# Moving the decode tile of a fused encoder step from the first run of tiles into the second

## The chip, the cores and the metric

The kernel runs on one core of one Trainium2 chip. The metric is the device time of one execution in microseconds (us), and the number quoted is the median of several executions. Kernel and data are float32 throughout.

## The reference

There are 1024 prompt rows and 32 decode ("sample") rows with 160 keys of their own, each of 1024 channels.

```python
h = rmsnorm(x); z = h @ w_in                       # latents, diff q/k/v, memory q
o_a = latent attention, 8 heads, chunk-causal      # keys up to the tile's own end
o_b = differential attention, 8 heads, two maps    # then a per-head rmsnorm
o_m = attention into 256 memory tokens, 4 heads
merged = g_a*(o_a @ w_br_a) + g_b*(o_b @ w_br_b) + g_m*(o_m @ w_br_m)   # gates = sigmoid(h @ w_gate)
x = x + merged @ w_o
h2 = rmsnorm(x)
sc = (h2 @ peer_wq) . subkeys                      # 8 heads, two halves of 128 keys
idx, g = top 16 of the 256 pair sums, softmax      # per row and head, of 16384 experts
y = rmsnorm(x + sum(g * gelu(peer_u[idx] . h2) * peer_v[idx]))
```

## The kernel before

The 1056 rows are nine tiles of 128 rows (tile 8, `SAMPLE`, has 32 real rows). `RUNS` groups them into three spans, and every span passes through the dense stages inputs, attend, merge, out and score (span 0 has a memory stage too) in this order. A `Span` has `nt` tiles, `width = 128*nt` and `n` real columns: 288, 384 and 384. In inputs the sample tile is worked on as a full tile; in merge it adds only its 32 columns; in out it is one more row tile; in attend it adds 20 jobs (8 latent, 8 differential, 4 memory).

Beside the dense stages runs the expert stream. It is one long list of steps, one for each group of 128 rows and one expert rank: 64 groups for the prompt tiles (eight heads each) and 2 for the sample tile, 16 steps each, 1056 in all. In step k GpSimd issues an indirect gather of 128 rows of `peer_u` (512 KB) and, 48 steps later (`V_LAG`), one of 128 rows of `peer_v`. VectorE makes the dot product (L1894), and TensorE adds up the weighted v rows, four steps in one "quad" of 16 matmuls (L2060). Eight buffers (`SLOTS_G`) stand for each of the two tables; a gather waits until its buffer's last reader is done (L628, L637). The order of the groups is `ORDER`, the order of tiles in `RUNS`, so the experts of a span can start only when its first scores are stored.

Every engine's program is one list in which dense work and steps are interleaved by `weave` after a plan (L531): each dense tick gets a number of steps that must come before it. The plan's costs are written down in `ticks` (L513). For span i > 0 the score stage begins at step `first = PRELUDE + 16*FIRST[place] - 24`, which is 270 for span 1 and 654 for span 2; its end is due 88 steps later.

Span 0 uses two turn banks and two output banks of PSUM in attend, spans 1 and 2 one of each (L1204). `score_sp` starts the loads of the next span's inputs. SBUF regions of the stages lie over one another. The first gate weights (`DF_w`, 1 MB) and branch weights (`DF_w_br`, 0.5 MB) of merge have a region that is free during attend, and are loaded there (L1260), before the merge stage is opened. `D_hT` is loaded when the attend tiles under it are out of use (L1261).

```python
1260  self.load_merge(eng, sp, 0, 0)
1261  eng.wait_ge(self.c_weighed, self.c_job0[i] + (PAIRS - 1) * o.n + o.last[m["under_hT"]] + 1)
1262  eng.dma_start(self.D[i]["hT"][:, :, :], ...).then_inc(self.d_h, 16)
```

The per-head norm of the differential output is done once per head pair, by a few VectorE instructions over all tiles of the span at once (`square_o`, `norm_o`).

Of the kernel before, what the change touches and what calls it, by code (L numbers as in the profile page):

```python
# [16 lines left out]
P = 128  # L17
# [61 lines left out]
RUNS = ((0, 1, SAMPLE), (2, 3, 4), (5, 6, 7))  # L79
# [145 lines left out]
class Kernel:  # L225
# [8 lines left out]
    def memory(self):  # L234
# [32 lines left out]
        for sp in SPANS:  # L267
            above_hT = 0
            if sp.i:
                above_hT = self.top + DC * sp.width  # L270
                with ExitStack() as ctx:
                    self.A.append(self.inputs_memory(ctx, sp, sb))
            with ExitStack() as outer:
                first = sb(outer, f"DF_w{sp.i}", [P, DC, 2 * P]), sb(outer, f"DF_w_br{sp.i}", [P, 4, 2 * P])
                with ExitStack() as ctx:
                    self.pad(ctx, f"C_over_hT{sp.i}", above_hT, sb)
                    self.C.append(self.attend_memory(ctx, sp, sb))
                    above_attend = self.top
                with ExitStack() as ctx:
                    h2T = sb(ctx, f"h2T{sp.i}", [P, DC, sp.n])  # L280
                    self.F.append(self.score_memory(ctx, sp, sb, first))
                with ExitStack() as ctx:
                    fits = 2 if above_hT - self.top >= 2 * sp.n else 0
                    gate = [sb(ctx, f"D_gate{sp.i}_{k}", [P, sp.n]) for k in range(fits)]
                    self.pad(ctx, f"D_over_hT{sp.i}", above_hT, sb)
                    hT = sb(ctx, f"D_hT{sp.i}", [P, DC, sp.n]) if sp.i else None
                    mergedT = sb(ctx, f"mergedT{sp.i}", [P, DC, sp.n])
                    with ExitStack() as inner:
                        self.D.append(self.merge_memory(inner, sp, sb, first, above_attend, hT, gate))
# [59 lines left out]
    def attend_memory(self, ctx, sp, sb):  # L349
# [16 lines left out]
        m["o_sq"] = sb(ctx, f"C_o_sq{i}", [P, nt * 2, VD])  # L366
# [5 lines left out]
    def merge_memory(self, ctx, sp, sb, first, above_attend, hT, gate):  # L372
        m, i = {}, sp.i
        m["w_gate"] = [first[0]] + [sb(ctx, f"D_w_gate{i}_{b}", [P, DC, 2 * P]) for b in range(1, BRANCHES)]
        m["w_br"] = [first[1]] + [sb(ctx, f"D_w_br{i}_{b}", [P, 4, 2 * P]) for b in range(1, BRANCHES)]
        m["gate"] = gate or [sb(ctx, f"D_gate{i}_{k}", [P, sp.n]) for k in range(2)]
        m["part"], m["acc"] = sb(ctx, f"D_part{i}", [P, sp.n]), [sb(ctx, f"D_acc{i}_{k}", [P, sp.n]) for k in range(2)]
        m["w_o_at"] = self.top
        m["w_o"] = [sb(ctx, f"DE_w_o{i}_{c}", [P, D]) for c in range(W_O_HEAD if sp.n <= W_O_EARLY else 0)]
        self.pad(ctx, f"D_below_oT{i}", above_attend, sb)  # L380
        m["oT"] = sb(ctx, f"CD_oT{i}", [P, BRANCHES * 4, sp.n])
        m["hT"] = hT or sb(ctx, f"D_hT{i}", [P, DC, sp.n])
        return m
# [50 lines left out]
    def semaphores(self):  # L434
# [35 lines left out]
        self.d_h, self.d_w = sem("d_h"), [sem(f"d_w{b}") for b in range(BRANCHES)]  # L470
# [756 lines left out]
    def attend_sp(self, eng, sp):  # L1227
# [32 lines left out]
        self.load_merge(eng, sp, 0, 0)  # L1260
# [116 lines left out]
    def attend_act(self, act, sp):  # L1377
# [69 lines left out]
    def attend_dve(self, dve, sp):  # L1447
# [37 lines left out]
        o_sq, o_rs = m["o_sq"], m["o_rs"]  # L1485

        def square_o(g):
            dve.wait_ge(self.c_taken, self.c_job0[i] + g * o.n + o.last["diff"] + 1)
            dve.tensor_tensor(o_sq[:, :, :], heads_view, heads_view, ALU.mult)
            dve.drain()  # L1490
            dve.tensor_reduce(o_rs[:, :], o_sq[:, :, :], AX, ALU.add)
            dve.drain()
            dve.tensor_scalar(m["o_ms"][:, :], o_rs[:, :], 1.0 / VD, EPS, ALU.mult, ALU.add).then_inc(self.c_squares, 1)

        def norm_o(g):
# [3 lines left out]
            n = 2 * nt  # L1499
# [37 lines left out]
    def load_merge(self, eng, sp, g, b):  # L1537
        m, a, cols = self.D[sp.i], self.a, slice(2 * P * g, 2 * P * (g + 1))
        if g:
            eng.wait_ge(self.d_projected, D_UNITS * sp.i + UNITS * (g - 1) + 2 * b + 2)  # L1540
        w = a["w_gate"][:, b * D:(b + 1) * D].rearrange("(c p) n -> p c n", p=P)
        eng.dma_start(m["w_gate"][b][:, :, :], w[:, :, cols]).then_inc(self.d_w[b], 16)
        w = a[("w_br_a", "w_br_b", "w_br_m")[b]].rearrange("(c p) n -> p c n", p=P)
        eng.dma_start(m["w_br"][b][:, :, :], w[:, :, cols]).then_inc(self.d_w[b], 16)

    def merge_pe(self, pe, sp):
        m, i, n = self.D[sp.i], sp.i, sp.n
        pe.wait_ge(self.d_h, 16 * (i + 1))
        for unit in range(D_UNITS):
# [4 lines left out]
            if par == 0:  # L1554
                pe.wait_ge(self.d_w[b], 32 * (DC // 2 * i + g + 1))
# [610 lines left out]
```

## Time and profile before

| what | value |
|---|---|
| median of 3 executions | 4224.04 us (4218.73 to 4224.42) |
| the profiled execution | 4218.74 us, its span 4217.0 us |
| TensorE busy | 2788.6 us, 66% |
| VectorE busy | 2351.8 us, 56% |
| GpSimd busy (issuing gathers) | 2385.6 us, 57% |
| ScalarE busy | 840.4 us, 20% |
| data moved | 1376.70 MB, of which the gathers 1107.43 MB |
| first gather issued | 599.4 us |

The busy shares are means over stages with different limits. The first 599 us hold no expert work; from 3210 us on there is nothing but expert work. The stretch between holds both.

### The profile page before, as it was taken

The numbers are of one execution on the slowest core, as the hardware profiler recorded it, in microseconds if no ns is written. First come the engines' busy times: TensorE is split into PE (matmuls) and PEld (weight loads), VectorE is DVE, ScalarE is ACT, GpSimd is POOL, SyncE is SP. The second block draws the span as 40 slices with busy tenths as digits, with TensorE's granted clock in tenths as the row PEclk, the third lists the DMA queues.
The fourth block names the chain that finished last, engine by engine and source line by source line (L and its number), as shares of the span: only waits on it lengthen the run. The fifth ranks groups of instructions, "written<-read, shape, count | busy, mean of one in ns | idle before, by whom it ended". The sixth has DMA issues, their size and how long they took to land.

```text
span 4217.0 us, 38861 instructions
## 1 busy us (share of the span) xinstructions
PE 2788.6 (66%) x12071; PEld 1470.6 (35%) x12071; DVE 2351.8 (56%) x6012; ACT 840.4 (20%) x1881; POOL 2385.6 (57%) x2148
## 2 busy tenths in 40 slices
PE   7979987877779974558677778987454333333234
PEld 4657755543445431234444444443121000000000
DVE  1133145567865545656387776644566666656650
ACT  1243011224431111112143342111011000000000
POOL 1000013557766637756376676654777777777774
PEclk9968998977779997879887778998686555555556
DMA  6334366999999989989899999997999999999997
GB/s 223 109 95 132 123 244 240 334 340 375 367 369 385 379 337 365 389 308 390 319 362 345 368 387 381 377 357 290 366 393 377 386 376 347 384 375 372 360 374 258
DMA packets 542876, 1376.70 MB, mean 326 GB/s; under 512 B 50672, under 2 KB 248880, under 8 KB 542672
## 3 DMA queue, kind: packets, MB, share of 16 engines
q0 software_dynamic: 304128, 1107.43, 69.5%
q1 hardware_dynamic: 223328, 244.23, 17.5%
q10 hardware_dynamic: 15216, 22.56, 1.7%
q8 instruction: 99, 1.62, 0.2%
q14 instruction: 105, 0.86, 0.1%
HBM read 1320.44 MB, written 53.59 MB: 326 GB/s over the span
## 4 chain that ended last, share of the span: by engine, by line
POOL 29%; PE 28%; DMA 15%; issue 12%; DVE 10%; DVEq 2%; ACT 2%; SPq 1%; ACTq 0%; PEldq 0%; POOLq 0%; PEld 0%
POOL G_v_rows L659 15%; POOL G_u_rows L659 14%; DMA G_v_rows<-in_peer_v,G_idxT 6%; PE scores L808 6%; PE scores L1560 6%; PE y_sum L2060 4%; DVE G_u_rows L1894 3%; PE scores L1564 3%; PE scores L1749 3%; DMA scratch_dkT<-A_dkT 2%; DMA G_u_rows<-in_peer_u,G_idx 2%; DMA A_w_in<-in_w_in 1%; PE scores L1305 1%; PE scores L1646 1%; DMA F_skT<-scratch_skT 1%
## 5 line engine op out<-in xcount | busy, mean ns | idle before, releaser
L659 POOL DMA_INDIRECT G_u_rows<-in_peer_u,G_idx x1056 | 1193.0, 1130 | 733.2 <-issue 310.7
L659 POOL DMA_INDIRECT G_v_rows<-in_peer_v,G_idxT x1056 | 1178.1, 1116 | 715.5 <-PE y_sum L2060 397.8
L1894 DVE CUSTOM_DVE_ANT_0 G_u_rows<-G_u_rows,G_h 128x1024 f32<-128x1024 f32 x1056 | 1274.4, 1221 | 516.3 <-DMA G_u_rows<-in_peer_u,G_idx 495.9
L2060 PE MATMUL y_sum<-G_v_rows,G_zw 128*32 128x512 f32 x4224 | 766.2, 862 | 973.2 <-DMA G_v_rows<-in_peer_v,G_idxT 969.6
L2060 PEld LDWEIGHTS y_sum<-G_v_rows,G_zw 128*32 128x32 f32 x4224 | 151.7, 138 | 1465.1 <-issue 1462.2
L808 PE MATMUL scores<-A_w_in,A_hT 128*128 128x256 f32 (+2 forms) x864 | 224.0, 420 | 38.9 <-DMA A_w_in<-in_w_in 31.6
L1560 PE MATMUL scores<-D_hT,D_w_gate 128*128 128x384 f32 (+1 forms) x768 | 239.1, 465 | 0.0
L621 POOL MEMSET G_zw<- 128x1024 f32 x2 | 1.9, 964 | 359.9 <-SPq L589 359.9
L808 PEld LDWEIGHTS scores<-A_w_in,A_hT 128*128 128x128 f32 x864 | 170.4, 200 | 91.0 <-DMA A_w_in<-in_w_in 32.8
L1560 PEld LDWEIGHTS scores<-D_hT,D_w_gate 128*128 128x128 f32 x768 | 144.9, 191 | 96.8 <-issue 21.5
L1323 PE MATMUL turn<-ident,C_probs 128*128 128x128 f32 x635 | 135.6, 330 | 59.8 <-ACT C_pT L1404 45.9
L1794 DVE COPY F_sc<-scores 128x256 f32<-128x256 f32 (+1 forms) x72 | 29.3, 422 | 212.2 <-PE scores L1760 212.1
L2017 ACT ACTIVATE G_gelus<-G_dots 128x16 f32<-128x16 f32 x66 | 14.2, 216 | 660.3 <-DVEq L1898 659.9
L1391 ACT ACTIVATE C_probs<-C_probs,C_ntop 128x128 f32<-128x128 f32 (+5 forms) x144 | 104.8, 729 | 198.7 <-DVEq L1465 198.5
L1593 DVE TENSOR_TENSOR D_part<-D_gate,scores 128x384 f32<-128x384 f32 (+1 forms) x48 | 25.0, 520 | 212.4 <-ACT D_gate L1579 212.1
L1323 PEld LDWEIGHTS turn<-ident,C_probs 128*128 128x128 f32 x635 | 86.3, 171 | 152.9 <-ACT C_pT L1404 78.0
L808 PE MATMUL scores<-A_hT,A_w_in 128*128 128x384 f32 x384 | 133.7, 503 | 8.9 <-issue 8.9
L1305 PE MATMUL scores<-C_k_diff,C_q_diff 32*128 32x512 f32 (+4 forms) x416 | 108.2, 629 | 38.2 <-DVE C_ntop L1462 31.6
L1749 PE MATMUL scores<-h2T,F_w_q 128*128 128x384 f32 (+1 forms) x384 | 123.7, 481 | 14.6 <-DMA F_skT<-scratch_skT 14.6
L1404 ACT ACTIVATE C_pT<-turn 128x512 f32<-128x512 f32 (+3 forms) x216 | 102.7, 475 | 144.3 <-PE turn L1323 143.8
L1749 PE MATMUL scores<-h2T,DF_w 128*128 128x384 f32 (+1 forms) x384 | 127.9, 492 | 1.0 <-issue 0.7
L1305 PE MATMUL scores<-C_k_mla,C_q_mla 104*128 104x512 f32 (+4 forms) x208 | 98.6, 594 | 44.7 <-SPq L589 32.1
(278 smaller groups left out, 3859.4 us busy)
## 6 DMA issues: line engine op xcount, KB each, us to landing
A_w_in<-in_w_in SPq DMA_DIRECT2D x24, 1024.0 KB, 10.1
D_w_gate<-in_w_gate SPq DMA_DIRECT2D x24, 1024.0 KB, 16.3
G_u_rows<-in_peer_u,G_idx POOLq DMA_INDIRECT x1056, 7.7
G_v_rows<-in_peer_v,G_idxT POOLq DMA_INDIRECT x1056, 7.4
DF_w<-in_w_gate SPq DMA_DIRECT2D x12, 1024.0 KB, 21.3
DF_w<-in_peer_wq SPq DMA_DIRECT2D x12, 1024.0 KB, 9.7
F_w_q<-in_peer_wq SPq DMA_DIRECT2D x12, 1024.0 KB, 7.4
G_sc<-scratch_sc ACTq DMA_DIRECT2D x66, 128.0 KB, 6.0
```

The costliest lines, as they stand in the source:

```text
L659: pool.indirect_dma_start(out=buf[:, :], out_offset=None, in_=table, in_offset=bass.IndirectOffsetOnAxis(ap=rows, axis=0)).then_inc(signal ...
L808: last = pe.matmul(self.ps_m[n % 4][:, 0:width], lhs[c], rhs[c], start=(c == 0), stop=(c == len(lhs) - 1))
L1305: last = pe.matmul(self.ps_s[(slot + k) % 2][:, c:c + n], lhs, rhs, start=True, stop=True)
L1323: last = pe.transpose(ps_t[at % banks][0:w, b - c:b - c + P], probs[:, b:b + w], ident[:, :])
L1391: act.activation(probs[:, 0:keys], src[:, 0:keys], ACT.Exp, bias=m["ntop"][:, col:col + 1], scale=-1.0 if kind == "diff" else 1.0, accum_o ...
L1404: last = act.activation(m["pT"][j % 2][:, c:c + full], src[:, 0:full], ACT.Copy)
L1560: pe.matmul(gates[:, 0:n], m["w_gate"][b][:, c, block], m["hT"][:, c, :], start=(c == 0), stop=(c == DC - 1))
L1564: last = pe.matmul(branch[:, 0:n], m["w_br"][b][:, c, block], m["oT"][:, 4 * b + c, :], start=(c == 0), stop=(c == 3))
L1646: last = pe.matmul(self.ps_s[t % 2][0:r, 512 * half:512 * half + 512], mergedT[:, c, t * P:t * P + r], m["w_o"][c][:, 512 * half:512 * hal ...
L1749: last = pe.matmul(self.ps_m[k % 2][:, 0:n], w[:, c, j * P:(j + 1) * P], m["h2T"][:, c, :], start=(c == 0), stop=(c == DC - 1))
L1894: dve.tensor_tensor_reduce(out=self.u_rows[slot][:, :], in0=self.u_rows[slot][:, :], in1=self.h2[t % 2][:, :], scale=1.0, scalar=0.0, op0= ...
L2060: last = pe.matmul(self.ps_y[32 * c:32 * (c + 1), cols], self.zw[b % 2][:, lo:lo + 32], self.v_rows[(4 * quad + c) % SLOTS_G][:, cols], st ...
```

## The change

The tile runs become (0, 1), (2, 3, 4, SAMPLE), (5, 6, 7). The spans have 256, 416 and 384 columns. The expert groups of the sample tile come sixth in `ORDER` and no longer third. From the plan's arithmetic the score stage of span 1 begins at step 238 and no longer at 270, that of span 2 stays at 654.

To make 416 columns fit, memory is laid out anew: `w_br[0]` leaves the region that is free during attend; its load (`load_branch`) now stands behind the opening of the merge stage, and TensorE waits for it on a semaphore of its own, behind the gate products. The buffer `o_sq` is gone, so square and norm are done head by head. The memory branch's output `oT_mem` lies in a low region. Out may place x1 and h2 under the early `w_o` rows.

```diff
-RUNS = ((0, 1, SAMPLE), (2, 3, 4), (5, 6, 7))
+RUNS = ((0, 1), (2, 3, 4, SAMPLE), (5, 6, 7))
...
-                first = sb(outer, f"DF_w{sp.i}", [P, DC, 2 * P]), sb(outer, f"DF_w_br{sp.i}", [P, 4, 2 * P])
+                first = sb(outer, f"DF_w{sp.i}", [P, DC, 2 * P]), sb(outer, f"F_skT{sp.i}_0", [P, 2, P])
+                low = max(above_hT, self.top + PAIRS * sp.n)
...
-        m["o_sq"] = sb(ctx, f"C_o_sq{i}", [P, nt * 2, VD])
...
-        m["oT"] = sb(ctx, f"CD_oT{i}", [P, BRANCHES * 4, sp.n])
+        m["oT"] = {k: sb(ctx, f"CD_oT_{k}{i}", [P, PAIRS, sp.n]) for k in ("mla", "diff")}
+        m["oT"]["mem"] = oT_mem
...
-        self.load_merge(eng, sp, 0, 0)
+        self.load_gate(eng, sp, 0, 0)
...
         def square_o(g):
             dve.wait_ge(self.c_taken, self.c_job0[i] + g * o.n + o.last["diff"] + 1)
-            dve.tensor_tensor(o_sq[:, :, :], heads_view, heads_view, ALU.mult)
-            dve.drain()
-            dve.tensor_reduce(o_rs[:, :], o_sq[:, :, :], AX, ALU.add)
-            dve.drain()
-            dve.tensor_scalar(m["o_ms"][:, :], o_rs[:, :], 1.0 / VD, EPS, ALU.mult, ALU.add).then_inc(self.c_squares, 1)
+            for k in range(2 * nt):
+                half, lo = divmod(VD * k, sp.n // P * P)
+                junk = m["oT"][("diff", "mla")[half]][:, g, lo:lo + VD]
+                dve.tensor_tensor_reduce(out=junk, in0=heads_view[:, k, :], in1=heads_view[:, k, :], scale=1.0 / VD, scalar=EPS,
+                                         op0=ALU.mult, op1=ALU.add, accum_out=m["o_ms"][:, k:k + 1])
+            dve.drain().then_inc(self.c_squares, 1)
...
-            dve.tensor_tensor(o_sq[:, :, :], heads_view, o_rs[:, :].unsqueeze(2).to_broadcast([P, n, VD]), ALU.mult)
-            dve.drain()
-            dve.tensor_tensor(heads_view, o_sq[:, :, :], self.g_o[:, :].unsqueeze(1).to_broadcast([P, n, VD]), ALU.mult).then_inc(self.c_normed, 1)
+            for k in range(2 * nt):
+                last = dve.scalar_tensor_tensor(out=heads_view[:, k, :], in0=heads_view[:, k, :], scalar=o_rs[:, k:k + 1], in1=self.g_o[:, :],
+                                                op0=ALU.mult, op1=ALU.mult)
+            last.then_inc(self.c_normed, 1)
...
         for g in range(DC // 2):
             for b in range(BRANCHES):
                 if g or b:
-                    self.load_merge(eng, sp, g, b)
+                    self.load_gate(eng, sp, g, b)
+                self.load_branch(eng, sp, g, b)
...
+            if par == 0:
+                pe.wait_ge(self.d_w_br[b], 16 * (DC // 2 * i + g + 1))
             for c in range(4):
```

## Rows read from the trace of the kernel before

**Rows 1.** Windows by stage: us, busy PE, PEld, DVE, ACT, POOL (count), clock, DMA, GB/s.

```profile
18.00:187.00 169.00, 150.35 (x582) 104.81 (x580) 23.97 (x82) 33.75 (x69) 0.00 (x0) 0.95 0.55 174
231.00:374.00 143.00, 118.00 (x516) 88.50 (x516) 61.53 (x264) 86.91 (x328) 0.00 (x0) 0.63 0.28 83
374.00:513.00 139.00, 138.78 (x572) 108.79 (x573) 17.30 (x38) 12.81 (x25) 1.85 (x2) 1.00 0.42 137
...
653.00:887.00 234.00, 175.39 (x715) 114.94 (x715) 126.54 (x349) 47.11 (x95) 103.41 (x89) 0.89 0.86 302
887.00:1235.00 348.00, 259.55 (x1332) 139.71 (x1332) 284.18 (x762) 149.81 (x377) 246.37 (x217) 0.75 0.98 363
1235.00:1466.00 231.00, 222.28 (x832) 116.21 (x832) 129.16 (x318) 38.69 (x60) 143.85 (x128) 0.98 1.03 380
1466.00:1562.00 96.00, 71.73 (x244) 32.58 (x244) 44.84 (x102) 11.58 (x22) 41.01 (x40) 0.87 0.86 332
1562.00:1836.00 274.00, 150.59 (x649) 67.25 (x650) 167.48 (x410) 29.18 (x54) 200.24 (x166) 0.77 1.00 373
1836.00:2085.00 249.00, 183.84 (x797) 112.23 (x795) 114.79 (x324) 45.72 (x91) 123.88 (x116) 0.88 0.93 345
2085.00:2586.00 501.00, 377.10 (x2068) 210.32 (x2068) 402.66 (x966) 201.30 (x428) 346.92 (x312) 0.79 0.98 361
2586.00:2815.00 229.00, 214.88 (x804) 112.09 (x808) 127.68 (x310) 40.59 (x62) 140.29 (x127) 0.97 1.02 379
...
3210.00:4117.00 907.00, 285.23 (x1264) 53.99 (x1264) 559.17 (x1377) 71.92 (x135) 705.22 (x633) 0.56 0.99 372
```

**Rows 2.** The same windows of line L1894 alone (two instructions for each step).

```profile
653.00:887.00 234.00, 68.37 (x114) 0.89 0.86 302
887.00:1235.00 348.00, 135.63 (x222) 0.75 0.98 363
...
3210.00:4117.00 907.00, 390.47 (x636) 0.56 0.99 372
```

**Rows 3.** Waits of GpSimd in the window 653 to 887.

```profile
POOL G_u_rows L659 <- DVE G_dots L1894: 75.7, 16, 17.3
```

**Rows 4.** Waits of GpSimd in the window 887 to 1235.

```profile
POOL G_v_rows L659 <- PE y_sum L2060: 20.9, 9, 3.6
POOL G_u_rows L659 <- DVE G_dots L1894: 17.1, 1, 17.1
```

**Rows 5.** Waits: who waited for whom, us in total, times, longest; window 231 to 374.

```profile
PE scores L1305 <- DMA C_k_mla<-scratch_kT: 12.6, 1, 12.6
```

**Rows 6.** Chain that ended last: start us, us, what; pieces of merge, out, score.

```profile
508.35 3.88 PE scores L1560 x16
512.23 1.95 PE scores L1564 x8
...
515.96 27.73 PE scores L1646 x64
...
544.57 13.87 PE scores L1646 x32
...
632.24 7.97 PE scores L1749 x32
...
1426.09 5.36 PE scores L1560 x16
1431.45 2.58 PE scores L1564 x8
```

**Rows 7.** The quads' group in attend of span 1: busy us, mean ns, idle before.

```profile
L2060 PE MATMUL y_sum<-G_v_rows,G_zw 128*32 128x512 f32 x432 | 80.1, 880 | 12.9 <-DMA G_v_rows<-in_peer_v,G_idxT 12.9
```

**Rows 8.** DMA issues of the window 1190 to 1300: KB each, us to landing.

```profile
D_w_br<-in_w_br_b SPq DMA_DIRECT2D x2, 512.0 KB, 20.3
DE_w_o<-in_w_o SPq DMA_DIRECT2D x3, 512.0 KB, 10.2
```

**Rows 9.** VectorE groups by form in attend of span 0: busy us, mean ns.

```profile
L1489 DVE TENSOR_TENSOR C_o_sq<-C_o_diff 128x384 f32<-128x384 f32 x4 | 2.2, 558 | 0.2
```

More of the change, by code:

```diff
@@ L282, in memory @@
                 with ExitStack() as ctx:
-                    fits = 2 if above_hT - self.top >= 2 * sp.n else 0
-                    gate = [sb(ctx, f"D_gate{sp.i}_{k}", [P, sp.n]) for k in range(fits)]
-                    self.pad(ctx, f"D_over_hT{sp.i}", above_hT, sb)
+                    self.pad(ctx, f"D_over_hT{sp.i}", low, sb)
                     hT = sb(ctx, f"D_hT{sp.i}", [P, DC, sp.n]) if sp.i else None
@@ L288, in memory @@
                     with ExitStack() as inner:
-                        self.D.append(self.merge_memory(inner, sp, sb, first, above_attend, hT, gate))
+                        self.D.append(self.merge_memory(inner, sp, sb, first, above_attend, hT, oT_mem))
                     with ExitStack() as inner:
@@ L370, in attend_memory, with merge_memory @@
         return m
-    def merge_memory(self, ctx, sp, sb, first, above_attend, hT, gate):
+    def merge_memory(self, ctx, sp, sb, first, above_attend, hT, oT_mem):
         m, i = {}, sp.i
         m["w_gate"] = [first[0]] + [sb(ctx, f"D_w_gate{i}_{b}", [P, DC, 2 * P]) for b in range(1, BRANCHES)]
-        m["w_br"] = [first[1]] + [sb(ctx, f"D_w_br{i}_{b}", [P, 4, 2 * P]) for b in range(1, BRANCHES)]
-        m["gate"] = gate or [sb(ctx, f"D_gate{i}_{k}", [P, sp.n]) for k in range(2)]
+        m["w_br"] = [sb(ctx, f"D_w_br{i}_{b}", [P, 4, 2 * P]) for b in range(BRANCHES)]
+        m["gate"] = [sb(ctx, f"D_gate{i}_{k}", [P, sp.n]) for k in range(2)]
         m["part"], m["acc"] = sb(ctx, f"D_part{i}", [P, sp.n]), [sb(ctx, f"D_acc{i}_{k}", [P, sp.n]) for k in range(2)]
@@ L390, in out_memory @@
         m["ms"], m["root"], m["rs"] = (sb(ctx, f"E_{n}{i}", [P, 2]) for n in ("ms", "root", "rs"))
+        rows = ["x1", "h2"]
         if head:
+            while self.top + 2 * D <= at:
+                n = rows.pop(0)
+                m[n] = [sb(ctx, f"E_{n}{i}_{k}", [P, D]) for k in range(2)]
             assert self.top <= at, (self.top, at)
             self.pad(ctx, f"E_over_w_o{i}", at + len(head) * D, sb)
-        for n in ("x1", "h2"):
+        for n in rows:
             m[n] = [sb(ctx, f"E_{n}{i}_{k}", [P, D]) for k in range(2)]
@@ L400, in score_memory @@
         m["w_q"] = [first[0], sb(ctx, f"F_w_q{i}_1", [P, DC, QUERY])]
-        m["skT"] = [first[1][:, 0:2, 0:P], sb(ctx, f"F_skT{i}_1", [P, 2, P])]
+        m["skT"] = [first[1], sb(ctx, f"F_skT{i}_1", [P, 2, P])]
         m["qT"] = [sb(ctx, f"F_qT{i}_{k}", [P, 2, sp.n]) for k in range(2)]
@@ L468, in semaphores @@
         self.c_inverse, self.c_squares, self.c_roots, self.c_normed = (sem(n) for n in ("c_inverse", "c_squares", "c_roots", "c_normed"))
-        self.d_h, self.d_w = sem("d_h"), [sem(f"d_w{b}") for b in range(BRANCHES)]
+        self.d_h, self.d_w, self.d_w_br = sem("d_h"), [sem(f"d_w{b}") for b in range(BRANCHES)], [sem(f"d_w_br{b}") for b in range(BRANCHES)]
         self.d_projected, self.d_opened, self.d_gated = sem("d_projected"), sem("d_opened"), sem("d_gated")
@@ L1554, in merge_pe @@
             if par == 0:
-                pe.wait_ge(self.d_w[b], 32 * (DC // 2 * i + g + 1))
+                pe.wait_ge(self.d_w[b], 16 * (DC // 2 * i + g + 1))
             if unit >= 2:
@@ L1562, in merge_pe @@
                 pe.wait_ge(self.c_turn_out, self.c_turn0[i] + C_OF[i].turns)
+            if par == 0:
+                pe.wait_ge(self.d_w_br[b], 16 * (DC // 2 * i + g + 1))
             for c in range(4):
-                last = pe.matmul(branch[:, 0:n], m["w_br"][b][:, c, block], m["oT"][:, 4 * b + c, :], start=(c == 0), stop=(c == 3))
+                last = pe.matmul(branch[:, 0:n], m["w_br"][b][:, c, block], m["oT"][("mla", "diff", "mem")[b]][:, c, :], start=(c == 0), stop=(c == 3))
             last.then_inc(self.d_projected, 1)
```

21 lines of the change are left out of this document (11 added, 10 removed).

## The prediction

> **What bounds the kernel now.** I read the window table by stage first, then the steps in each window, then GpSimd's waits. The reader is to see four kinds of stretch. Up to the first gather at 599 us only dense work runs, and most of it is TensorE: 150 of 169 us in inputs, 139 of 139 in merge [rows 1]. The DMA engines are half idle there (0.55, 0.28, 0.42). From 3210 us on only the experts run: 318 steps in 907 us [rows 2], 2.85 us a step, with the DMA share at 0.99. No earlier start of anything but the steps themselves changes this rate. Between them both kinds of work share the time. Inputs is bound by the dense work: 57 steps in 234 us [rows 2] at a DMA share of 0.86, while GpSimd waits 75.7 us for VectorE to free buffers [rows 3]. In attend of span 1, 111 steps take 348 us, 3.14 us a step, with the DMA at 0.98 and GpSimd waiting 38 us for buffers [rows 2, 4]; TensorE is busy for 260 us and VectorE for 284 us. So it is bound by the transfers with the engines close behind. In merge TensorE (222 of 231 us) and the DMA (1.03) are both full. In score the DMA share is 1.00: the steps pace it.
>
> So the time is the moment when step 654 is reached (the score stage of span 2, 2931 us now) and what follows, which the change leaves alone. That moment depends on how early steps begin, and on how many the dense work of span 1 can hide.
>
> **The change, part by part.** *Span 0 loses the sample tile.* Nothing overlaps here, so each removal is on the path. Inputs: 150.4 us of TensorE for three tiles, a third is 50; weight loads that no longer hide take some back: -47. Attend: (143 - 12.6 of the first load) / 60 jobs is 2.2 us a job [rows 1, 5], 20 jobs: -42 (the sample's jobs have short keys). Merge: a unit is 3.88 + 1.95 = 5.83 us [rows 6]; 256 of 288 columns in 24 units: -15.6. Out: three row tiles take 41.6 us of matmuls, one is 13.9 [rows 6]: -14. First score head, 7.97 us [rows 6], a ninth less and one row tile less: -2. The hT load has two jobs of cover and not three, and the branch weights arrive just in time: +2. Sum -119: first gather at about 480 us. The other seven heads: -8.
>
> *Span 1 gains it.* Inputs: the fourth tile's 50 us of TensorE, and one more round of store and reload of the single `dkT` buffer (12), since the stage is bound by dense work: +62. Bounds: 40, if the idle quarter of TensorE takes some in, and 78 (234/3).
>
> Attend: 80 jobs and 96 steps in place of 60 and 110. Of TensorE: 20 jobs at about 1.9 us (118 us for 60 [rows 1]) less 3.5 quads of 3.0 us (80.1 us in 27 quads, part of the 260 [rows 7]): +27, to 287. Of VectorE: the sample's jobs about 20 us and the head-by-head norm 8, less 14 steps at 559/318 = 1.76 us [rows 1, 2]: +3, to 287. Of the transfers: -14 steps, 40 us. Both engines would be at 82 to 85% of 348 us, where VectorE stands now. I take +5. Bounds: -44, if the stage stays paced by the steps (14 at 3.14), and +46 (the 20 jobs at span 0's 2.2 us with nothing gained from fewer steps, plus 2).
>
> Merge: a unit is 5.36 + 2.58 = 7.94 us in the chain [rows 6], 416 of 384 columns makes +0.65, 24 units +15.5; 14 steps fewer are 3.5 quads of 2.0 us less: -7; the wait for the branch weights, below: +5. Sum +13. TensorE stays the bound, and the transfers it could have carried (14 steps, 40 us) are lost to this stage.
>
> Out: one row tile of 13.9 us [rows 6] and its turns, +16 (bounds 10 and 32, a third of 96). Score: paced by its 88 steps as before, +2.
>
> *The wait for `w_br[0]`.* Its load is now issued when merge opens. TensorE first does the gate products of unit 0, 5.4 us, and then waits; behind it stand every later unit and the quads between them, and behind those the v buffers and GpSimd. Half-megabyte loads of this stretch land after 10.2 to 20.3 us [rows 8], the longer ones behind another megabyte. The first in the queue should be at the lower end: about 10 us, a stall of 5. The gate weights of unit 2 come behind it, and are nearly late too. Bounds: 0 and 15 per span. The Trainium skill, "DMA: Bandwidth & Descriptors", section "Anatomy of one DMA", gives about 2.0 us and bytes/436 GB/s for one transfer, which is 3.2 us here, an estimate: by it no wait appears and the sum is 10 less. The trace disagrees, at 10.2 to 20.3 us with full queues [rows 8].
>
> *The norm head by head.* Before, 558 ns for 384 columns [rows 9], and four such for each pair of heads. After, 2*nt short ones of each of two kinds, by the width some 0.3 us each: per pair about 0.8 us more in spans 1 and 2 for three tiles, 2 for four; span 0 gains nothing. It is counted in attend above; in span 2 the transfers cover it (3 us if they don't).
>
> *Span 2 has the same dense work and 32 more steps to hide.* By the plan 57, 173 and 71 steps in inputs, attend and merge against 52, 157 and 64. Inputs has a DMA share of 0.93 [rows 1]: 5 steps, +8 of 14. Attend, 0.98 at 361 GB/s: 16 steps at 2.85 are 46; some of that goes into the time in which TensorE holds the buffers: +38. Merge, 1.02: 7 steps are 20 us of transfers, 3.5 of TensorE: +12, and the branch weights +5. Out +2. Sum +65. Bounds: 40 and 91 (32 at 2.85).
>
> *The sum.* -119 - 8 + 62 + 5 + 13 + 16 + 2 = -29 at the end of score 1, at step 326 and no longer 357. +65 in span 2: +36 in all. Against the profiled execution, 4218.7 us, that is 4255; the median of the runs shown is 5.3 above it, and I give the prediction against the median: 4224 + 36 = 4260. A second way to see it: span 1 hands over 29 us early, but with 32 fewer steps done, worth 91 us at the tail's rate; the last spans hide some 26 of these.
>
> **The rivals.** *A, attend of span 1 stays paced by the steps.* Then 14 fewer steps make it 44 us shorter and the 20 jobs vanish in the slack. The end is 49 us earlier than forecast: 4211, faster by 0.3%. For it: the DMA share of 0.98 and only 38 us of GpSimd waiting for buffers. Against it: VectorE at 284 and TensorE at 260 of 348 us are too near. It decides from the point where attend 1 takes less than about 317 us.
>
> *B, the transfers are the bound from the first gather on.* Then nothing is lost by fewer steps under span 1, and the gain is the earlier start, 119 us, less some 20 us for the tile's own traffic moved behind it: about 4125. Against it: GpSimd's 75.7 us of waits in inputs [rows 3] and the share of 0.86 to 0.88 in inputs and out [rows 1]; TensorE's full merge.
>
> *C, dense work in span 1 costs more than its engine time.* Spans 1 and 2 have one bank each for turns and outputs, and each job is a chain over three engines. With attend 1 at +46 and both merges waiting 15 us for the branch weights and inputs at +78: +77 on the forecast, 4337.
>
> *D, no visible change.* Attend of span 1 takes some 36 of A's 49 us back: the slack in it is just what the tile needs, and the end stays within 8 us of 4224.
>
> **How the numbers follow.** Forecast 0.57, with its own range 4235 to 4295; A 0.14; B 0.05; C 0.12; D 0.12. A change of 0.2%, 8.4 us, is about what a measurement of this kernel can tell from none. Slower: the forecast and C, 0.69. Within: most of D and a little of A's upper end, 0.12. Faster: the rest, 0.19. The range takes the forecast, D, A and the lower part of C: 4195 to 4300; out of it are B, most of C and the far end of A, under 0.2.
>
> **What would show it.** First gather at 480 us (right within 10). Inputs of span 1 near 296 us, attend 350, merge 244 with TensorE busy over 95% and a DMA share that falls from 1.03 to about 0.9; out 112. TensorE waits of about 5 us at the first L1564 of spans 1 and 2, ended by the `w_br_a` load. The score stage of span 1 begins near 1540 us (1562 now), that of span 2 near 2967, and the tail keeps 2.85 us a step. The prediction is wrong if attend 1 is under 317 us, or if span 2 takes the 32 steps for less than 30 us.

## The result and the profile after

The changed kernel takes 4246.95 us (median of 10 executions, 4230.29 to 4258.42) against 4224.42 us (11 executions of the kernel before on the same chip, 4218.73 to 4233.21). The ratio is 1.0051, with a 95% interval of 1.0036 to 1.0065: slower by 0.5%, or 22.5 us. The forecast was +36, with its own range of +11 to +71.

The profiled execution of the changed kernel took 4261.56 us (span 4259.8), 15 us above its median, and that of the kernel before (span 4217.0) 6 us below its own. So stage times of this pair, set against each other, add up to 43 us, and not to the 22.5 of the medians. Where a size matters below, a second profiled execution of the changed code stands beside it (`changed_again`, span 4235.7).

These are the windows by stage after, in the columns of [rows 1]: inputs, attend and merge of span 0, then inputs, attend, merge, out and score of span 1, inputs, attend, merge and out of span 2, and last the same stretch of the tail. Each window runs from the stage's first TensorE instruction to that of the next stage; only the first and the last have round bounds.

```profile
18.00:140.00 122.00, 101.21 (x430) 78.70 (x429) 16.14 (x57) 23.29 (x48) 0.00 (x0) 0.91 0.67 209
189.10:285.70 96.60, 77.76 (x328) 57.33 (x328) 41.98 (x212) 61.82 (x216) 0.43 (x1) 0.62 0.24 75
285.70:414.70 129.00, 127.27 (x577) 111.27 (x577) 16.90 (x40) 12.66 (x25) 1.42 (x2) 0.98 0.47 151
...
551.70:805.30 253.60, 215.56 (x805) 134.79 (x805) 113.15 (x319) 53.64 (x107) 86.73 (x78) 0.91 0.76 267
805.30:1183.80 378.50, 298.90 (x1472) 175.51 (x1473) 277.40 (x856) 170.65 (x482) 212.18 (x192) 0.73 0.86 307
1183.80:1421.80 238.00, 230.34 (x784) 114.91 (x784) 109.76 (x260) 37.19 (x54) 108.30 (x101) 0.98 0.89 308
1421.80:1503.10 81.30, 71.57 (x225) 28.10 (x225) 37.67 (x80) 11.36 (x23) 31.05 (x29) 0.90 0.84 302
1503.10:1806.20 303.10, 176.64 (x737) 79.80 (x738) 174.97 (x431) 29.22 (x54) 213.81 (x177) 0.79 0.98 361
1806.20:2070.60 264.40, 186.28 (x816) 111.53 (x816) 125.26 (x346) 45.98 (x91) 139.80 (x128) 0.86 0.93 349
2070.60:2600.60 530.00, 393.05 (x2117) 213.66 (x2117) 432.85 (x1099) 208.24 (x440) 377.01 (x339) 0.78 0.99 366
2600.60:2871.50 270.90, 232.15 (x880) 118.09 (x881) 151.89 (x377) 45.99 (x68) 170.73 (x156) 0.95 1.03 380
2871.50:2956.80 85.30, 60.87 (x201) 24.64 (x201) 45.42 (x101) 13.55 (x24) 38.83 (x34) 0.82 0.83 309
...
3210.00:4117.00 907.00, 294.39 (x1308) 61.29 (x1308) 568.56 (x1417) 77.24 (x145) 704.58 (x632) 0.59 0.99 373
```

The windows of [rows 1] have round bounds, a few us off the first instruction of a stage. For an exact comparison, here are the same stages of the kernel before, cut as above: inputs, attend, merge, out and score of span 1, and inputs, attend, merge and out of span 2.

```profile
671.90:887.80 215.90, 165.22 (x671) 107.51 (x671) 110.72 (x307) 44.45 (x89) 98.22 (x85) 0.90 0.88 311
887.80:1235.10 347.30, 259.55 (x1332) 139.71 (x1332) 284.28 (x762) 149.81 (x377) 246.37 (x217) 0.75 0.98 364
1235.10:1469.50 234.40, 222.28 (x832) 116.21 (x832) 132.03 (x326) 38.69 (x60) 144.67 (x128) 0.97 1.03 380
1469.50:1533.40 63.90, 55.53 (x184) 24.18 (x185) 31.68 (x64) 10.20 (x18) 24.14 (x23) 0.91 0.78 296
1533.40:1835.00 301.60, 165.80 (x704) 74.66 (x704) 177.67 (x439) 30.56 (x58) 215.60 (x181) 0.77 1.01 375
1835.00:2085.00 250.00, 184.82 (x800) 113.22 (x800) 114.79 (x324) 45.72 (x91) 124.58 (x117) 0.88 0.93 345
2085.00:2586.20 501.20, 377.11 (x2069) 210.36 (x2069) 402.66 (x966) 201.50 (x428) 347.03 (x313) 0.79 0.98 361
2586.20:2834.90 248.70, 223.58 (x832) 116.52 (x832) 143.39 (x352) 43.52 (x67) 151.03 (x136) 0.96 1.01 375
```

The reader is to see a gain that is handed back in two places. Work on span 1 begins 120 us earlier (551.7 for 671.9). Its five stages then take 37.7, 31.2, 3.6, 17.4 and 1.5 us more, 91 in all, so 29 us are left when span 2 begins (1806.2 for 1835.0). In the second profile they take 82 us more, and 40 us are left (1794.5). Inputs, attend, merge and out of span 2 have the same dense work and more steps (328 dot products for 297) and take 14.4, 28.8, 22.2 and 7.7 us more. Score of span 2, which begins at the same step as before, begins 44 us later (2956.8 for 2912.5; in the second profile 21 us later), and from there to the end it is 1303 us after and 1304.5 before. The loss is made before that point.

In attend of span 1 the DMA share has fallen from 0.98 to 0.86 and the rate from 364 to 307 GB/s. TensorE is busy for 299 of 378 us, VectorE for 277: no engine is full. Here are the waits of GpSimd in that window, in the columns of [rows 4], and the largest ones of VectorE and ScalarE. Behind them stand three rows of the same stage of the kernel before:

```profile
POOL G_v_rows L664 <- PE y_sum L2071: 121.5, 16, 29.8
ACT C_probs L1396 <- DVEq L1470: 87.6, 32, 6.1
DVE C_ntop L1472 <- PE scores L1310: 70.8, 21, 33.2
...
ACT C_probs L1396 <- DVE C_ntop L1472: 61.0, 38, 5.2
ACT C_pT L1409 <- PE turn L1328: 41.2, 44, 3.7
```

```profile
ACT C_probs L1391 <- DVEq L1465: 79.8, 23, 8.1
DVE C_ntop L1467 <- PE scores L1305: 38.8, 9, 25.1
ACT C_pT L1404 <- PE turn L1323: 35.2, 31, 3.1
```

GpSimd's waits for free buffers were 38 us [rows 4] and are 121.5 now (106.5 in the second profile); with the steps alone taken away (`fewer_steps`, below) they are 64.1. ScalarE waits for VectorE, VectorE for TensorE, ScalarE again for TensorE's turns: a chain of short operations that passes from engine to engine. It was there before as well; what has grown is the number of its links. The gathers wait for the quads that stand between these operations in TensorE's program.

One number puts the stage in order. Its length less TensorE's busy time is 347.3 - 259.6 = 88 us before and 378.5 - 298.9 = 80 now. It is 77 to 86 in the other kernels below, save one: there TensorE's idle time nearly stays, and the stage grows or shrinks by about what TensorE's busy time does. The one is `three_tiles_first`, whose attend of span 1 has 157 steps and a DMA share of 1.01 and leaves TensorE idle for 176 of 481 us.

### The profile page after: what moved, and what is told of

The parts are those of the page before. It is cut to its first block, busy times and chain, and to the rows that moved or that the text cites. A ratio compares the mean times of both kernels' runs of the same rounds, so it can differ in the third digit from the quotient of the medians.

```text
span 4259.8 us, 39000 instructions
## 1 busy us (share of the span) xinstructions
PE 2812.0 (66%) x12071; PEld 1484.7 (35%) x12071; DVE 2350.7 (55%) x6168; ACT 846.8 (20%) x1884; POOL 2379.3 (56%) x2148
## 4 chain that ended last, share of the span: by engine, by line
PE 33%; POOL 28%; DMA 13%; issue 11%; DVE 9%; ACT 3%; DVEq 3%; SPq 1%; PEldq 0%; ACTq 0%; POOLq 0%; PEld 0%
POOL G_v_rows L664 15%; POOL G_u_rows L664 13%; PE scores L813 7%; PE scores L1569 7%; DMA G_v_rows<-in_peer_v,G_idxT 5%; PE y_sum L2071 5%; PE scores L1575 3%; PE scores L1760 3%; PE scores L1657 3%; DVE G_u_rows L1905 2%; DMA scratch_dkT<-A_dkT 2%; PE scores L1310 1%; PE o L1345 1%; DMA F_skT<-scratch_skT 1%; ACT C_probs L1396 1%
## 5 line engine op out<-in xcount | busy, mean ns | idle before, releaser
L1569 PE MATMUL scores<-D_hT,D_w_gate 128*128 128x256 f32 (+2 forms) x768 | 238.0, 463 | 0.0
L1328 PE MATMUL turn<-ident,C_probs 128*128 128x128 f32 (+1 forms) x647 | 141.4, 335 | 53.0 <-ACT C_pT L1409 41.7
L1396 ACT ACTIVATE C_probs<-C_probs,C_ntop 128x768 f32<-128x768 f32 (+7 forms) x144 | 104.8, 729 | 205.7 <-DVEq L1470 205.7
L1328 PEld LDWEIGHTS turn<-ident,C_probs 128*128 128x128 f32 (+1 forms) x647 | 90.9, 175 | 152.0 <-ACT C_pT L1409 68.9
L813 PE MATMUL scores<-A_hT,A_w_in 128*128 128x256 f32 (+2 forms) x384 | 134.1, 505 | 11.2 <-issue 11.2
L1805 DVE COPY F_sc<-scores 128x256 f32<-128x256 f32 x72 | 29.2, 421 | 199.7 <-PE scores L1771 198.7
L1760 PE MATMUL scores<-h2T,F_w_q 128*128 128x256 f32 (+2 forms) x384 | 127.7, 493 | 15.1 <-DMA F_skT<-scratch_skT 15.1
L1472 DVE TENSOR_REDUCE C_ntop<-scores 128x1 f32<-128x256 f32 (+6 forms) x108 | 65.6, 607 | 130.6 <-PE scores L1310 129.3
L1604 DVE TENSOR_TENSOR D_part<-D_gate,scores 128x256 f32<-128x256 f32 (+2 forms) x48 | 25.0, 521 | 203.6 <-ACT D_gate L1590 203.3
L1310 PE MATMUL scores<-C_k_mla,C_q_mla 104*128 104x512 f32 (+3 forms) x208 | 101.8, 611 | 42.2 <-SPq L594 30.0
## 6 DMA issues: line engine op xcount, KB each, us to landing
D_w_gate<-in_w_gate SPq DMA_DIRECT2D x24, 1024.0 KB, 11.4
```

The lines of the kernel that those rows point to most:

```text
L813: last = pe.matmul(self.ps_m[n % 4][:, 0:width], lhs[c], rhs[c], start=(c == 0), stop=(c == len(lhs) - 1))
L1310: last = pe.matmul(self.ps_s[(slot + k) % 2][:, c:c + n], lhs, rhs, start=True, stop=True)
L1328: last = pe.transpose(ps_t[at % banks][0:w, b - c:b - c + P], probs[:, b:b + w], ident[:, :])
L1396: act.activation(probs[:, 0:keys], src[:, 0:keys], ACT.Exp, bias=m["ntop"][:, col:col + 1], scale=-1.0 if kind == "diff" else 1.0, accum_o ...
L1569: pe.matmul(gates[:, 0:n], m["w_gate"][b][:, c, block], m["hT"][:, c, :], start=(c == 0), stop=(c == DC - 1))
L1760: last = pe.matmul(self.ps_m[k % 2][:, 0:n], w[:, c, j * P:(j + 1) * P], m["h2T"][:, c, :], start=(c == 0), stop=(c == DC - 1))
```

## The experiments

Each of the ten kernels was timed beside the kernel before, on three chips. The first group takes the change apart.

**The memory layout alone** (the changed kernel with the old runs).

```diff
-RUNS = ((0, 1), (2, 3, 4, SAMPLE), (5, 6, 7))
+RUNS = ((0, 1, SAMPLE), (2, 3, 4), (5, 6, 7))
```

> The changed kernel with its new memory layout and its head-by-head norm, but with the old runs of tiles (0, 1, SAMPLE), (2, 3, 4), (5, 6, 7). Theory H (hiding: the loss comes from moving the tile, which leaves 32 steps fewer to hide under span 1): the layout costs 5 to 12 us, from the wait for the branch weights in span 2 (5.8 us in the changed kernel's trace) and the short norm instructions, so 4229 to 4236. Rival M (the layout and the norm are the whole loss, the move of the tile is neutral): 4244 to 4250.

Measured: 4224.17 us against 4226.02, ratio 0.9996 (0.9985 to 1.0007). I had expected 4229 to 4236. The new regions, the later `w_br` load and the norm head by head together cost nothing that can be seen (3 us at most, by the interval). The 22 us come from the runs.

**The plan alone** (the kernel before; only the score stage of span 1 begins at step 238).

```diff
-            first = PRELUDE + TOPK * FIRST[sp.place] - 24
+            first = PRELUDE + TOPK * FIRST[sp.place] - 24 - (32 if sp.i == 1 else 0)
```

> The kernel before, with the plan's first step of span 1's score stage lowered by 32 (238 and not 270), nothing else. The dense work of each span stays, only 32 steps move from span 1 to behind it. Theory H: the dense work of span 1 cannot go much faster than it does, so attend of span 1 falls from 347 to 310 to 325 us and merge from 234 to 220 to 228; score 1 begins 35 to 50 us earlier, and the 32 steps come back as 60 to 75 us in span 2: the end is 15 to 35 us later, 4239 to 4259. Rival A/B (the steps pace span 1, at 2.85 us each): score 1 begins about 90 us earlier, attend 1 takes 305 or less, and the end moves by less than 8 us.

Measured: 4241.43 us, ratio 1.0042 (1.0027 to 1.0057), +15 us by the medians and +18 by the ratio. Attend of span 1 fell to 330.9 us only, where I had expected 310 to 325; the rest came as expected. The windows of inputs, attend and merge of span 1, and of attend of span 2:

```profile
670.10:875.70 205.60, 162.95 (x639) 108.38 (x639) 96.87 (x269) 42.51 (x82) 80.66 (x70) 0.89 0.82 288
875.70:1206.60 330.90, 246.40 (x1285) 133.22 (x1285) 256.31 (x690) 141.42 (x368) 209.21 (x190) 0.77 0.92 334
1206.60:1428.70 222.10, 216.32 (x801) 115.05 (x801) 123.30 (x301) 38.68 (x60) 120.29 (x110) 0.99 0.98 359
...
2049.30:2584.00 534.70, 390.10 (x2116) 212.59 (x2117) 433.25 (x1049) 206.72 (x439) 385.05 (x344) 0.78 1.00 373
```

With 32 steps fewer in span 1 its score stage begins 39 us earlier (1494.4 for 1533.4), so a step hidden there costs 39/32 = 1.2 us, and 16.4/15 = 1.1 in attend. Score of span 2 begins 25 us later: the same steps cost 64/32 = 2.0 us in span 2. This kernel holds the steps of the changed one and none of its move of dense work. It loses 15 of the 22.5 us; the intervals of the two ratios overlap, so that the changed kernel loses more than this one is not shown. Set beside it, the changed kernel has its first gather 111 us earlier (487.7 for 598.3), and yet its score of span 1 begins no earlier: at 1503.1 us, 1493.6 in the second profile, for 1494.4. At equal steps, the tile's dense work in span 1 costs the whole of the earlier start.

**The norm over all heads at once** (the changed kernel with `o_sq`, `square_o` and `norm_o` as before).

```diff
+        m["o_sq"] = sb(ctx, f"C_o_sq{i}", [P, nt * 2, VD])
...
-            for k in range(2 * nt):
-                half, lo = divmod(VD * k, sp.n // P * P)
-                junk = m["oT"][("diff", "mla")[half]][:, g, lo:lo + VD]
-                dve.tensor_tensor_reduce(out=junk, in0=heads_view[:, k, :], in1=heads_view[:, k, :], scale=1.0 / VD, scalar=EPS,
-                                         op0=ALU.mult, op1=ALU.add, accum_out=m["o_ms"][:, k:k + 1])
+            dve.tensor_tensor(o_sq[:, :, :], heads_view, heads_view, ALU.mult)
...
```

> The changed kernel with the norm of the differential output done over all tiles at once again, with a buffer o_sq of its own; the tile stays in span 1. Theory H: 1 to 2 us less VectorE time for each head pair of span 1, mostly under the transfers: 0 to 6 us faster than the changed kernel, 4241 to 4247. Rival M: the norm is a large part of the loss, 12 to 22 us faster.

Measured: 4257.87 us, ratio 1.0073 (1.0059 to 1.0087), against 1.0051 and 1.0057 for the changed kernel in its two series. I had expected 0 to 6 us less than the changed kernel, and not more. Attend of span 1 takes 379.5 us in it and 378.5 without. The short instructions are not the cost; the wide ones gain nothing, and whether they lose some us these intervals, which overlap, do not settle.

**The first branch weights loaded during attend again** (the changed kernel).

```diff
-                first = sb(outer, f"DF_w{sp.i}", [P, DC, 2 * P]), sb(outer, f"F_skT{sp.i}_0", [P, 2, P])
+                first = sb(outer, f"DF_w{sp.i}", [P, DC, 2 * P]), sb(outer, f"DF_w_br{sp.i}", [P, 4, 2 * P])
...
+        self.load_branch(eng, sp, 0, 0)
```

> The changed kernel with the first branch weights in a region of their own again, loaded during attend as in the kernel before; the tile stays in span 1. Theory H: takes away the one wait seen (5.8 us in span 2), 0 to 8 us faster than the changed kernel, 4239 to 4247. Rival M: 12 us or more faster.

Measured: 4243.18 us, ratio 1.0040 (1.0027 to 1.0052). That is 4 to 7 us less than the changed kernel by the ratios, with intervals that overlap. The trace of the changed kernel has one wait for branch weights in all. Its timeline of TensorE at the opening of merge in span 2 (start us, us, instruction, in brackets the idle time before it and what ended it):

```profile
2600.55 5.40 PE L1569 MATMUL scores<-D_hT,DF_w 128*128 128x384 f32 x16 [0.25 <-issue]
2611.74 4.75 PE L1575 MATMUL scores<-CD_oT_mla,D_w_br 128*128 128x384 f32 x8 [5.78 <-DMA D_w_br<-in_w_br_a]
```

and in span 1:

```profile
1183.82 8.33 PE L1569 MATMUL scores<-D_hT,DF_w 128*128 128x416 f32 x16 [0.26 <-issue]
1191.99 2.96 PE L1575 MATMUL scores<-CD_oT_mla,D_w_br 128*128 128x416 f32 x8
1194.87 1.92 PE L2071 MATMUL y_sum<-G_v_rows,G_zw 128*32 128x512 f32 x16
1196.73 5.85 PE L1569 MATMUL scores<-D_hT,DF_w 128*128 128x416 f32 x16
```

Here no wait stands before L1575. The load landed 5.1 us after its issue at 1184.26, and in span 2 it took 10.6. The first gate product took 8.33 us where the next took 5.85, and the granted clock of 1183.8 to 1192.2 was 0.70, against 1.00 right behind. So the load was there at about the time at which even a product of 5.85 us would have ended. The same stretch of span 2 without the wait (`branch_early`):

```profile
2579.86 7.09 PE L1571 MATMUL scores<-D_hT,DF_w 128*128 128x384 f32 x16 [0.26 <-issue]
2586.78 2.74 PE L1577 MATMUL scores<-CD_oT_mla,DF_w_br 128*128 128x384 f32 x8
```

The next gate product begins 11.5 us after the first there (2591.31), and 17.7 us after it with the wait (2618.27; 17.0 in the second profile). That is 6 us at the opening of the stage. The whole of merge of span 2 is shorter by 1 to 3 us only (269.5 against 270.9 and 272.6), so most of the wait does not show in the length of the stage.

The second group asks what the tile costs elsewhere.

**The changed kernel again.** 

> The changed kernel itself, beside the others of this group. All theories: 4240 to 4255.

Measured: 4248.17 us against 4225.03, ratio 1.0057 (1.0044 to 1.0070): the result repeats.

**The tile in the last span.**

```diff
-RUNS = ((0, 1), (2, 3, 4, SAMPLE), (5, 6, 7))
+RUNS = ((0, 1), (2, 3, 4), (5, 6, 7, SAMPLE))
```

> The changed kernel with the runs (0, 1), (2, 3, 4), (5, 6, 7, SAMPLE). The first gather stays at 495 us; span 1 has three tiles and 238 steps before its scores, span 2 four tiles and 296. Theory H, worked out from the stage times of the run with fewer steps (span 1) and the changed kernel's price of the tile in a mixed span (128 us over the run with fewer steps): score 1 begins near 1376 us, score 2 near 2890 us at step 622, and 32 steps more remain behind it: 4270 to 4300. Rival E (the tile's dense work in a mixed span costs its engine time alone, about 80 us, because something else is the bound): 4235 to 4250. Rival B (the transfers are the bound from the first gather on): under 4200.

Measured: 4225.19 us against 4225.03, ratio 1.0000 (0.9988 to 1.0012). I had expected 4270 to 4300, from the price that the tile has in span 1; that fell. Span 0 and span 1 do as expected (first gather at 488.5; score of span 1 at 1377.7, 156 us earlier than before: 120 of them are the earlier start of span 1, 36 its four shorter stages with 32 fewer steps). Inputs, attend, merge and out of span 2 take 1153 us with the tile and 297 steps, where before they take 1078 with 297: the tile costs 75 us there, against 127 in the same four stages of span 1 (`fewer_steps` to changed, equal steps). So the score of span 2 begins 84 us earlier (2828.1 for 2912.5). But it begins at step 622 of the plan and not 654, and from there to the end it takes 95 us more (1400 for 1304.5), which is 32 steps at nearly 3 us. The two sides all but cancel.

**Three tiles in the first span.**

```diff
-RUNS = ((0, 1), (2, 3, 4, SAMPLE), (5, 6, 7))
+RUNS = ((0, 1, 2), (3, 4, SAMPLE), (5, 6, 7))
```

> The changed kernel with the runs (0, 1, 2), (3, 4, SAMPLE), (5, 6, 7). Span 0 takes 384 columns, span 1 288. The first gather comes near 670 us, 366 steps are to be done under span 1 and only 200 under span 2. Theory H: span 1 is now bound by the transfers (2.85 us a step and its own loads), score 1 begins near 1865 us; span 2's dense work, which hid 294 steps, goes little faster with 200, and about 90 us of transfers less are hidden there: 4400 to 4460. Rival S (only the start counts: 65 us later): 4280 to 4300.

Measured: 4368.01 us, ratio 1.0336 (1.0322 to 1.0349), a little below the 4400 to 4460 expected. The first gather comes at 669.6 us, 72 later than in `memory_only` (597.4). A late start with more steps to hide under span 1 is the dearest of the four divisions. Inputs, attend, merge and out of span 2 hide 200 steps where before they hide 297, with the same dense work, and take 900 us for 1078: 1.8 us a step, near the 2.0 above.

**Fewer steps under attend 1, more under merge 1** (the changed kernel; 75 steps under attend and 71 under merge in place of 97 and 49).

```diff
-        return out
+        shift = {(1, "attend"): 0.78, (1, "merge"): 1.44}
+        return [(i, name, cost * shift.get((i, name), 1.0)) for i, name, cost in out]
```

> The changed kernel with the plan's costs of span 1 changed: attend times 0.78, merge times 1.44, so 75 steps lie under attend 1 (96 in the changed kernel) and 68 under merge 1 (47). Nothing else. Theory H2 (attend 1 is a chain over three engines in which each step costs about 1.1 us, merge 1 is bound by TensorE where a step costs 0.5 us until the transfers are full): attend 1 from 378 to 350 to 360 us, merge 1 from 238 to 244 to 254: 5 to 15 us faster than the changed kernel. Rival (the steps pace attend 1 at 2.85 us): attend falls by 60 and merge grows by 60, no change in the end.

Measured: 4250.07 us, ratio 1.0061 (1.0048 to 1.0074). I had expected 5 to 15 us faster; nothing was gained. Attend and merge of span 1:

```profile
813.70:1167.60 353.90, 273.64 (x1393) 164.58 (x1393) 237.55 (x747) 163.24 (x469) 159.72 (x149) 0.74 0.76 262
1167.60:1429.30 261.70, 241.74 (x864) 116.47 (x864) 151.04 (x369) 44.29 (x67) 163.94 (x144) 0.97 1.00 369
```

Attend falls by 24.6 us, merge grows by 23.7: 1.1 us for each of 22 steps on either side. I had taken merge's price from TensorE's 2 us a quad, 0.5 us a step. In merge, where the DMA share is back at 1.00, TensorE's work is 11.4 us longer (230.3 to 241.7) and its idle time grows by 12 (7.7 to 20.0). In attend TensorE's busy time falls by 25.3 us (298.9 to 273.6), which is the whole of what the stage gives back.

The last group measures the disputed term, the tile's 20 attend jobs.

**The tile without its attend jobs, in span 1 and in the last span.** These two kernels leave out the attention of the tile, so its rows of the result are not the reference's. The plan's attend cost of that span is scaled up so that its number of steps stays (by 1.217 in span 1, as shown, and by 1.159 in the last span).

```diff
-                    for t in sp.tiles:
+                    for t in sp.tiles[:sp.prompt]:
...
-                out += [(sp.i, "attend", (0.8 if j[1] == "mem" else 1.2 if j[1] == "mla" else 1.6) + 0.0035 * j[4])] * 2
+                out += [(sp.i, "attend", (1.0 if sp.i != 1 else 1.217) * ((0.8 if j[1] == "mem" else 1.2 if j[1] == "mla" else 1.6) + 0.0035 * j[4]))] * 2
...
+        if sp.sample:
+            for o_kind in m["o"].values():
+                dve.memset(o_kind[:, nt - 1, :], 0.0)
```

> The changed kernel without the sample tile's 20 attend jobs in span 1 (its attention output is set to zero, so its rows of the result are not the reference's); the plan's attend costs are scaled so that the steps lie as before, 96 under attend 1. Theory H3 (under attend 1 the transfers have room once the steps are fewer, so each job costs its full chain): attend 1 falls by 42 to 50 us to about 331, and since nothing after it changes, the end comes 38 to 50 us earlier, 4198 to 4210. Rival (the jobs hide behind steps and transfers, as the prediction's +5 had it): less than 15 us.

> The kernel with the tile in the last span, again without the tile's 20 attend jobs (output zero for that tile) and with the plan's costs scaled so that the steps lie as before. Theory H3: attend of span 2, with longer key lists and a fuller DMA, hides a part of the 20 jobs: it falls by 20 to 33 us from 530, and the end comes 18 to 33 us earlier, 4192 to 4207. Rival (a job costs the same in either span): 42 to 50 us, like in span 1.

Measured: 4190.91 us in span 1, ratio 0.9916 (0.9893 to 0.9939), and 4188.64 in the last span, ratio 0.9907 (0.9886 to 0.9929); the kernel before took 4224.52 beside them. Less the ratios of the kernels with the jobs (1.0057 and 1.0000), that is 1.4% or 60 us in span 1, and 0.9% or 39 us in the last span, both more than I had expected (38 to 50, and 18 to 33); the pairs of profiled executions differ by 50 and 27 us. Here are attend of span 1 without and with the jobs (`no_tile_attend`, then `changed_again`), 96 steps in both:

```profile
798.40:1124.70 326.30, 246.69 (x1296) 137.83 (x1297) 257.77 (x769) 144.96 (x370) 213.73 (x192) 0.78 0.98 352
```

```profile
796.50:1174.20 377.70, 296.91 (x1472) 174.62 (x1473) 277.45 (x856) 170.54 (x482) 215.45 (x192) 0.73 0.87 308
```

And attend of span 2 with them and without (`tile_in_last_span`, then `no_tile_attend_last`), 154 steps in both:

```profile
1963.60:2493.80 530.20, 414.91 (x2225) 243.39 (x2225) 417.91 (x1121) 231.63 (x545) 342.95 (x302) 0.76 0.94 339
```

```profile
1963.30:2459.40 496.10, 372.30 (x2048) 207.80 (x2049) 402.04 (x1042) 204.89 (x432) 344.73 (x302) 0.80 1.00 362
```

In span 1 the 20 jobs cost 51.4 us, 2.6 each, and all of it is the stage's length: the DMA share falls from 0.98 to 0.87 with them. TensorE's busy time grows by 50.2 us, 2.5 a job, and VectorE's by 19.7; TensorE's idle time stays (80 and 81 us). In part the growth is work that was there before and now runs slower: the quads' 384 matmuls of the window take 70.2 us with the jobs and 65.7 without. In the last span, where 154 steps and not 96 have to be carried, they cost 34.1 us, 1.7 each: there the DMA share is 1.00 without them and 0.94 with them, and TensorE's busy time grows by 42.6 us, so 8 us of its idle time take in a part of them. That this part was being spent on transfers anyway fits the DMA shares; no run separates it.

## Why the prediction was right, and which terms were off

The sign and the outline were right: the earlier start is largely used up in span 1, and the steps that are no longer hidden there are paid for in span 2. The size, +36 for +22.5 (15 to 27 by the interval), was some 1.6 times too large. It comes from terms of which one, attend of span 1, failed in its mechanism, and others were off in the opposite direction. By the profiles the steps of the forecast stand thus (second profile in brackets where it differs):

- *Span 0.* Inputs -46.3 us (said -47), attend -41.9 (-42), merge -12.8 (-15.6), out -14.3 (-14). The first gather came 112 us earlier, not 119 (487.7 against 599.4), so within 10 us of the 480 forecast: merge gained less, and the stretch from the first score matmul to the first gather grew from 35.1 to 38.9 us where -2 was forecast. In the chain the store of the scores took 8.32 us where it took 6.13 before, and their load back 4.36 where it took 3.22. That part of the latency did not shrink with the tile.
- *Inputs of span 1* +37.7 (+30.8), said +62. It fell below the lower bound of 40. Its TensorE time grew by the 50 us that I gave it (215.6 for 165.2), but its idle time, 51 us before, fell to 38 where I had added 12.
- *Attend of span 1* +31.2 (+30.4), said +5. This is the step that failed. It is the sum of -17 for 15 fewer steps (`fewer_steps`) and +48 for the tile (378.5 against 330.9). I had let the jobs vanish in an engine room of 15 to 18%: +27 us of TensorE time, by my own sum, were to lengthen the stage by 5, since the transfers were taken as its bound. TensorE's time grew by 39 us (298.9 for 259.6), and its idle time of 88 us gave up 8 of them. The jobs cost their full length: `no_tile_attend` has them at 2.6 us each where I took 1.9 of TensorE, and a step taken away gave back 1.1 us and not the 3.14 of [rows 2]. So the idle time was not room. That the hand-overs of a chain from engine to engine make it is argued from the waits lists; that it stays at 77 to 88 us in this stage while jobs and steps change is shown, up to 111 steps. Rival A fell with this: attend 1 at 378.5 us is far from 317, and 14 transfers less were worth nothing like 44 us. The bound of +46 above it, which prices the jobs at span 0's 2.2 us and fewer steps at nothing, was the nearer model.
- *Merge of span 1* +3.6, said +13. The wait for the branch weights (5) did not come here, and 8 fewer steps alone gave 12 us (`fewer_steps`) where I had 7 for 14. The unit was well sized: the gate and branch products from 1196.73 to 1205.21 take 8.5 us, where 8.6 was forecast.
- *Out* +17.4, said +16; *score* +1.5 (-0.7), said +2. The prediction took 96 us for out and 1562 and 2931 us for the two starts of score, from the bounds of its windows [rows 1]; by the first score matmul they are 63.9, 1533.4 and 2912.5. So the signs that it names (out 112, score at 1540 and 2967) start from values that are 32, 29 and 19 us too high; its differences do not depend on them.
- *The start of span 2* came 28.8 us earlier (40.5), where -29 was said. This agreement is luck: attend was 26 us too cheap, and inputs 24 and merge 9 too dear.
- *Span 2.* Inputs +14.4 (+3.4), said +8; attend +28.8 (+28.3), said +38; merge +22.2 (+23.8), said +12 and 5 for the wait; out +7.7 (+5.9), said +2. The sum is +73 (+61), said +65, for 31 steps: 2.0 to 2.4 us a step. `fewer_steps`, in which nothing but the steps moved, gives 2.0.
- *The branch weights.* Forecast: 5 us in each of spans 1 and 2. There was one wait, of 5.78 us, in span 2. The 36 `w_br` loads of the kernel landed after 3.5, 11.8 and 27.7 us (least, median, most). The Trainium skill, "DMA: Bandwidth & Descriptors", section "Anatomy of one DMA", gives some 3.2 us for a transfer of this size, an estimate from its fit, which the section states for transfers that GpSimd issues; these are issued by SyncE. The least of the 36 comes near it, the median does not. What the wait is worth at the end `branch_early` leaves open: some 4 to 7 us by the ratios, with intervals that overlap, and 1 to 3 us in the length of merge.
- *The norm.* Counted at 8 us of VectorE in attend; `memory_only` and `wide_norm` show no cost. VectorE's busy time in attend 1 fell to 277 us, where I expected 287.
- *The tail* keeps 2.85 us a step: 907 us hold 632 gathers where they held 633 [rows 1].

Rival B fell at once: the first gather was 112 us earlier and nothing of it reached the end. Rival C had the right stage (a job costs the stage its full length) and the wrong total, since its other terms did not come. D needed an attend 1 of about 340 us (its 36 on top of A's 304); it took 378.5, and the cheaper inputs and merge made up for a part of that only. The whole in one line: the 32 steps moved out of span 1 cost 15 to 18 us by themselves (`fewer_steps`), measured; the tile's dense work costs in span 1 as much as the earlier start gives. Whether it costs more, and so makes the remaining 4 to 7 us, is within the intervals and not shown.

What stays open: how much of the 2.5 us of TensorE per job in span 1, against 2.0 in span 0 (busy 118.0 us before [rows 1] and 77.8 after, over 20 jobs), is the tile's own work, since the quads became slower too; why TensorE's idle time in attend of span 1 stays at 77 to 88 us; and whether the wide norm really is slower than the narrow one.

## What to carry to other kernels

Before adding dense work to a stage that looks bound by a stream of transfers, ask what the stage costs per job and per step apart: here a job cost its full 2.6 us and a step only 1.1, though the DMA share stood at 0.98 and the busiest engine at 82%. Busy shares below 100% were no room: take the idle time of the engine that carries the chain as a part of the stage that stays, until a run shows that added work fills it. Here that idle time was 88 us before and 80 after. And when overlapped work starts earlier, count how many of its steps the plan hides in each later stage: 32 steps moved from a stage where one costs 1.2 us to one where it costs 2.0 cost 15 us with no other change.

## What was not expected

- A step's price depends on where it is hidden: 1.1 us under attend 1, 1.1 under merge 1, 1.8 to 2.0 in span 2, 2.85 in the tail. In merge 1 I had expected 0.5, from TensorE's time alone.
- The granted clock of attend of span 1 was 0.78 without the tile's jobs and 0.73 with them, in the two windows above. More short jobs in the same chain came with a lower clock.
- After attend, which ends at a clock of 0.75 (1170 to 1184 us), the first gate product of merge ran 8.33 us and the second 5.85: the window of the first has a mean of 0.70, so it was partly at the lower level of 1.2 GHz, and from 1192 us on it was at 2.4 GHz (1.00). The branch weights landed 5.1 us after their issue here and 6.5 in the second profile, so it was mostly the quicker load, and only in the second profile the slow product too, that spared the wait.
- The changed kernel spread wider from run to run in its first series (4230 to 4258 us) than the one before (4219 to 4233). In the second series the two spread alike (4237 to 4253 and 4217 to 4232), so this is not shown to belong to the kernel.
